# Layer norm's and modulation's scale and shift as one scale and shift per condition, on ScalarE

## What was changed

The norm's gain and bias and the modulation's scale and shift are put together ahead of time into one scale and one shift for each feature and condition (`dve_fuse`, on VectorE, before the first residual). In the three stages ScalarE then applies them straight to VectorE's product with 1/std, one operation for each condition, and rounds to `hi` itself; VectorE's and GpSimd's modulating operations go away there. The product with 1/std is now written to the residual's tile. What the residual needs, ALPHA times the normed tokens, is made from it afterwards by ScalarE, chunk by chunk (`act_normed_alpha`, with gain and bias multiplied by ALPHA in advance), in the feed-forwards one step later than before. The unread matmuls between the chunks of stages 1 and 2 become 2 calls' worth in place of 3. Counts of semaphores elsewhere follow.

```diff
-ada_used ada_copied ada_turned mod_read mod_made mod_lat mod_ctx mod_hi mod_lo
+ada_used ada_copied ada_turned mod_read mod_made fused mod_lat mod_ctx mod_hi mod_lo
...
+        FUSE = T(AUX, [P, 3, 8, 2])
...
+        FUSED = [(0, 3, 4), (1, 0, 1), (1, 3, 4)]
+        def dve_fuse(e):
+            def both_conditions(name, i):
+                o = col[name] + 8 * i
+                return PAR[:, o:o + 8].unsqueeze(2).broadcast_to([P, 8, 2])
+            def part(l, q):
+                return MOD[:, l, 16 * q:16 * q + 16].rearrange("p (c j) -> p c j", j=2)
+            e.wait_ge(s["mod_made"], 12)
+            for i, (l, shift, scale) in enumerate(FUSED):
+                dve_step(e.tensor_tensor(FUSE[:, i], part(l, scale), both_conditions("ln_b", i), ALU.mult))
+            e.wait_ge(s["dve_step"], n_dve)
+            for i, (l, shift, scale) in enumerate(FUSED):
+                dve_step(e.tensor_tensor(part(l, shift), part(l, shift), FUSE[:, i], ALU.add))
+                dve_step(e.tensor_tensor(part(l, scale), part(l, scale), both_conditions("ln_g", i), ALU.mult))
+            e.wait_ge(s["dve_step"], n_dve)
+            for name in ("ln_g", "ln_b"):
+                v = PAR[:, col[name]:col[name] + 24]
+                t = e.tensor_scalar(v, v, ALPHA, None, ALU.mult)
+                t.then_inc(s["fused"], 1)
+        def dve_modulate_normed(e, q, i, src, dst, rs, hi, lo, tmp, coming):
+            N = rs.shape[-1]
+            wait_emptied(e, ("rs", LN_R[i]))
+            for k in range(KD + 2):
+                if k >= 2:
+                    c = k - 2
+                    e.wait_ge(s["mod_hi"], 8 * q + c + 1)
+                    e.tensor_tensor(lo[:, c, :], tmp[c % 4][:, 0:N], hi[:, c, :].bitcast(F32), ALU.subtract
+                                    ).then_inc(s["mod_lo"], 1)
+                if k < KD:
+                    e.tensor_tensor(dst[:, k, :], src[:, k, :], rs, ALU.mult).then_inc(s["ln_t"], 1)
+                if k == 3:
+                    split_lo(e, wts.span[coming][0] + AHEAD - 1)
+        def act_modulate_normed(e, q, i, l, parts, n, hi, tmp, coming):
+            _, shift, scale = FUSED[i]
+            N = sum(sl.stop - sl.start for _, sl in parts)
+            e.wait_ge(s["fused"], 2)
+            for k in range(KD + 1):
+                if k < KD:
+                    e.wait_ge(s["ln_t"], sum(LN_N[:i]) + k + 1)
+                    if k >= 4:
+                        e.wait_ge(s["mod_lo"], 8 * q + k - 3)
+                    for j, sl in parts:
+                        t = e.activation(tmp[k % 4][:, sl], n[:, k, sl], ACT.Identity, bias=mod(l, shift, k, j),
+                                         scale=mod(l, scale, k, j))
+                    t.then_inc(s["mod_lat"], 1)
+                if k >= 1:
+                    c = k - 1
+                    e.wait_ge(s["mod_lat"], MODULATED[q] + c + 1)
+                    e.activation(hi[:, c, :], tmp[c % 4][:, 0:N], ACT.Copy).then_inc(s["mod_hi"], 1)
+                if k == 3:
+                    split_hi(e, wts.span[coming][0] + AHEAD)
+        MODULATED = [0, 8, 16, 24]
+        def act_normed_alpha(e, q, i, x):
+            e.wait_ge(s["mod_hi"], 8 * q + 8)
+            for c in range(KD):
+                t = e.activation(x[:, c, :], x[:, c, :], ACT.Identity, bias=pc("ln_b", 8 * i + c), scale=pc("ln_g", 8 * i + c))
+            t.then_inc(s["x_alpha"], 1)
         def pe_modulated(e, q):
             def ready(k):
                 if 1 <= q <= 2 and k:
-                    pe_busy(e, 3)
+                    pe_busy(e, 2)
                 e.wait_ge(s["mod_lo"], 8 * q + k + 1)
...
-        def act_ffn(e, l, N, src, uh, tmp):
+        def act_ffn(e, l, N, src, uh, tmp, alpha):
             st = ("fi", l)
             for c in range(KF + 2):
                 if c < KF:
                     for n in wts.span[st, 2 * c]:
                         split_hi(e, n + 1 + AHEAD)
-                if c == 0:
-                    e.wait_ge(s["mod_lo"], 8 * (2 * l + 2))
-                    act_alpha(e, src, 2 * l + 1)
+                if c == 1:
+                    alpha()
...
-            act_modulate(e, 1, TT, Hh, tmpF, (("fi", 0), 0), make=lambda c: act_layer_norm_out(
-                e, 0, c, TX, X, lambda c: pc("ln_b", c), lambda c: pc("ln_g", c)))
-            act_ffn(e, 0, TT, X[:], UH, tmpF)
+            act_modulate_normed(e, 1, 0, 0, BOTH, X, Hh, tmpF, (("fi", 0), 0))
+            act_ffn(e, 0, TT, X[:], UH, tmpF, lambda: act_normed_alpha(e, 1, 0, X[:]))
             act_fm(e, ("fo", 0), cols(0, 8), None)
             act_layer_norm(e, 1, TT, D, TX, SQ1, MU[:], RS[:])
-            act_modulate(e, 2, TT, Hh, tmpM, ("dkv", 0), make=lambda c: act_layer_norm_out(
-                e, 1, c, TX, X, lambda c: pc("ln_b", 8 + c), lambda c: pc("ln_g", 8 + c)))
-            e.wait_ge(s["mod_lo"], 24)
-            act_alpha(e, X[:, :, LAT], 2)
+            act_modulate_normed(e, 2, 1, 1, BOTH, X, Hh, tmpM, ("dkv", 0))
+            act_normed_alpha(e, 2, 1, X[:, :, LAT])
             act_mla_inputs(e)
             act_attention(e)
             act_fm(e, "ao", cols(0, 8), None)
             act_layer_norm(e, 2, TC, D, TL, SQL, MUL[:], RSL[:])
-            act_modulate(e, 3, TC, HLh, tmpG, (("fi", 1), 0), pool=False, make=lambda c: act_layer_norm_out(
-                e, 2, c, TL, XF, lambda c: pc("ln_b", 16 + c), lambda c: pc("ln_g", 16 + c)))
-            act_ffn(e, 1, TC, XF[:], UH1, tmpG)
+            act_modulate_normed(e, 3, 2, 1, HF, XF, HLh, tmpG, (("fi", 1), 0))
+            act_ffn(e, 1, TC, XF[:], UH1, tmpG, lambda: act_normed_alpha(e, 3, 2, XF[:]))
...
+            dve_fuse(e)
             dve_residual(e, 0, "mo", 0, 2, BOTH, TX, X)
             dve_layer_norm(e, 0, TT, D, TX, MU[:])
-            dve_modulate(e, 1, 0, 3, 4, X, TT, BOTH, Hh, Hl, tmpF, 5, normed_chunk(e, 0), (("fi", 0), 0),
-                         make=lambda c: dve_layer_norm_out(e, 0, c, TX, RS[:]))
+            dve_modulate_normed(e, 1, 0, TX, X, RS[:], Hh, Hl, tmpF, (("fi", 0), 0))
             dve_ffn(e, 0, TT, UH, UL, tmpF)
             dve_residual(e, 1, ("fo", 0), 0, 5, BOTH, TX, X)
             dve_layer_norm(e, 1, TT, D, TX, MU[:])
-            dve_modulate(e, 2, 1, 0, 1, X, TT, BOTH, Hh, Hl, tmpM, 8, normed_chunk(e, 1), ("dkv", 0),
-                         make=lambda c: dve_layer_norm_out(e, 1, c, TX, RS[:]))
+            dve_modulate_normed(e, 2, 1, TX, X, RS[:], Hh, Hl, tmpM, ("dkv", 0))
             dve_mla_inputs(e)
             dve_attention(e)
             dve_residual(e, 2, "ao", 1, 2, [(0, LAT)], TL, X)
             dve_layer_norm(e, 2, TC, D, TL, MUL[:])
-            dve_modulate(e, 3, 1, 3, 4, XF, TC, HF, HLh, HLl, tmpG, 11, normed_chunk(e, 2), (("fi", 1), 0),
-                         make=lambda c: dve_layer_norm_out(e, 2, c, TL, RSL[:]))
+            dve_modulate_normed(e, 3, 2, TL, XF, RSL[:], HLh, HLl, tmpG, (("fi", 1), 0))
...
-            pool_modulate(e, 1, 0, 3, 4, X, BOTH, tmpF, 5, normed_chunk(e, 0))
             e.wait_ge(s["w_used"], wts.end((("fo", 0), 7)))
             e.dma_start(C2[:], I["k_second"]).then_inc(s["c2"], 16)
-            pool_modulate(e, 2, 1, 0, 1, X, BOTH, tmpM, 8, normed_chunk(e, 1))
```

More of the change, by code:

```diff
@@ L1290, in program @@
         LN_R = [4, 5, 8, 9, 11]
+        LN_OUT = {3: 0, 4: KD}
         def pe_layer_norm(e, i, sq, N):
@@ L1330, in dve_layer_norm_out @@
             e.tensor_tensor(t[:, c, :], t[:, c, :], rs, ALU.mult).then_inc(s["ln_t"], 1)
-        def normed_chunk(e, i):
-            return lambda c: e.wait_ge(s["ln_out"], sum(LN_N[:i]) + c + 1)
         FCOLS = [((o + c * P, P),) for c in range(KF) for o in (0, FF)]
@@ L1819, in pool_second @@
                 e.dma_start(dst, I[n][0].rearrange("(k p) m -> p k m", p=P)).then_inc(s["cw"], 16)
-            e.wait_ge(s["ln_out"], sum(LN_N[:4]))
+            e.wait_ge(s["ln_out"], LN_OUT[3] + KD)
             e.memset(CIN[:, :, 0:30], 0.0).then_inc(s["zpad"], 1)
@@ L2195, in act_conformer @@
             yield
-            e.wait_ge(s["ln_out"], sum(LN_N))
+            e.wait_ge(s["ln_out"], LN_OUT[4] + 4)
             e.wait_ge(s["z_silu"], SILU[2])
@@ L2484, in act_second @@
             for c in range(KD):
-                e.wait_ge(s["ln_out"], sum(LN_N[:3]) + c + 1)
+                e.wait_ge(s["ln_out"], LN_OUT[3] + c + 1)
                 act_square(e, X_RMS[0], c, SQB[:, c, :], XB[:, c, :])
```

## What the kernel has to compute

```python
def _layer_norm(x, g, b):
    xf = x.astype(jnp.float32)
    mu = jnp.mean(xf, -1, keepdims=True)
    var = jnp.mean(jnp.square(xf - mu), -1, keepdims=True)
    return ((xf - mu) * lax.rsqrt(var + EPS)).astype(x.dtype) * g + b

def _modulate(x, shift, scale):
    return x * (1 + scale) + shift
...
    for i in range(DEPTH):                 # DEPTH = 2; the first mixer is an mLSTM, the second an attention
        need_ctx = i < DEPTH - 1
        ...
        ml = _modulation(c, ada_w[i], ada_b[i])                # six vectors of 1024 for the latent
        mc = _modulation(c_ctx[None, :], ada_w[i], ada_b[i])   # six for the context
        hl = _modulate(x, ml[0], ml[1])
        hc = _modulate(xc, mc[0], mc[1])
        ...
        x = _layer_norm(ALPHA * x + ml[2] * yl, ln_g[i, 0], ln_b[i, 0])
        f = _conv_ffn(_modulate(x, ml[3], ml[4]), ffn_w_in[i], ffn_conv_w[i], ffn_conv_b[i], ffn_w_out[i])
        x = _layer_norm(ALPHA * x + ml[5] * f, ln_g[i, 1], ln_b[i, 1])
        if need_ctx:
            xc = _layer_norm(ALPHA * xc + mc[2] * yc, ln_g[i, 0], ln_b[i, 0])
            fc = _conv_ffn(_modulate(xc, mc[3], mc[4]), ffn_w_in[i], ffn_conv_w[i], ffn_conv_b[i], ffn_w_out[i])
            xc = _layer_norm(ALPHA * xc + mc[5] * fc, ln_g[i, 1], ln_b[i, 1])
```

## Baseline

| | before |
|---|---|
| time, median of 3 executions (lowest to highest) | 2165.5 us (2164.33 to 2169.82) |
| the profiled execution: its own time, its span | 2167.7 us, 2166.0 us |
| granted TensorE clock over the span | 0.961 |
| TensorE busy | 2005.3 us, 93% |
| VectorE busy | 983.8 us, 45% |
| ScalarE busy | 808.4 us, 37% |
| GpSimd busy | 136.9 us, 6% |
| TensorE's share of the chain that ended last | 80% (VectorE 11%, ScalarE 5%) |
| line 346 (`pe_busy` and others like it), TensorE | 596 matmuls, 75.4 us |

### Profiler output for the unedited kernel

One profiled execution on the slowest core, in us unless ns is written; L12 is line 12 of the kernel. 1 busy time (PEld: TensorE's weight loads), 2 busy tenths in 40 slices (PEclk: granted clock), 3 DMA queues, 4 the chain that ended last, 5 costly groups with the idle time before them and its releaser, 6 DMA issues.

```text
span 2166.0 us, 29898 instructions
## 1 busy us (share of the span) xinstructions
PE 2005.3 (93%) x12467; PEld 1638.0 (76%) x12467; DVE 983.8 (45%) x1674; ACT 808.4 (37%) x1376; POOL 136.9 (6%) x237
## 2 busy tenths in 40 slices
PE   4999999999998878999999999999999996889898
PEld 2777799987775556878888887867899985678766
DVE  2325411233222674264444225344676469655663
ACT  1324322233222233153333214444554353555464
POOL 6210000000101100010000001000000000000000
PEclk7999999999999889999999999999999998889999
DMA  8665444544552102313332331232465653235311
GB/s 254 212 196 152 140 157 146 153 140 118 165 155 89 39 20 59 97 49 98 97 97 83 100 90 53 59 76 78 127 185 171 192 158 98 68 78 129 98 40 40
DMA packets 360358, 246.70 MB, mean 114 GB/s; under 512 B 28199, under 2 KB 344085, under 8 KB 360224
## 3 DMA queue, kind: packets, MB, share of 16 engines
q1 hardware_dynamic: 342288, 186.51, 29.9%
q0 software_dynamic: 17616, 58.09, 8.6%
q10 hardware_dynamic: 320, 0.20, 0.0%
HBM read 239.50 MB, written 5.24 MB: 113 GB/s over the span
## 4 chain that ended last, share of the span: by engine, by line
PE 80%; DVE 11%; ACT 5%; DMA 2%; issue 2%; POOL 0%; SPq 0%; ACTq 0%; DVEq 0%; POOLq 0%
PE bank L429 19%; PE bank L431 18%; PE bank L430 18%; PE bank L492 4%; PE bank L493 4%; PE bank L494 4%; PE bank L612 2%; PE bank L1154 2%; DVE t L1855 2%; PE bank L1034 1%; DVE t L391 1%; ACT t L1319 1%; DVE t L1910 1%; DMA t<-in_ada_w 1%; PE bank L1264 1%
## 5 line engine op out<-in xcount | busy, mean ns | idle before, releaser
L429 PE MATMUL bank<-t,t 128*128 128x512 f32 (+1 forms) x2308 | 812.2, 352 | 21.9 <-DVE t L676 9.7
L430 PE MATMUL bank<-t,t 128*128 128x512 f32 (+1 forms) x2308 | 786.3, 341 | 0.0
L431 PE MATMUL bank<-t,t 128*128 128x512 f32 (+1 forms) x2308 | 786.3, 341 | 0.0
L391 DVE TENSOR_TENSOR t<-t,t 128x1024 fp32r<-128x1024 f32 (+3 forms) x358 | 412.6, 1161 | 558.1 <-ACT t L382 557.8
L382 ACT ACTIVATE t<-t 128x1024 fp32r<-128x1024 f32 (+3 forms) x358 | 360.3, 1008 | 787.5 <-PE bank L431 578.5
L429 PEld LDWEIGHTS bank<-t,t 128*128 128x128 f32 x2308 | 441.6, 191 | 112.8 <-issue 53.4
L431 PEld LDWEIGHTS bank<-t,t 128*128 128x128 f32 x2308 | 441.7, 191 | 49.1
L430 PEld LDWEIGHTS bank<-t,t 128*128 128x128 f32 x2308 | 442.5, 192 | 48.0 <-issue 2.9
L492 PE MATMUL bank<-t,t 128*128 128x256 f32 (+1 forms) x672 | 196.4, 292 | 5.9 <-DVE t L771 4.0
L493 PE MATMUL bank<-t,t 128*128 128x256 f32 (+1 forms) x672 | 192.1, 286 | 0.0
L494 PE MATMUL bank<-t,t 128*128 128x256 f32 (+1 forms) x672 | 191.9, 286 | 0.0
(11 more groups left out here) (308 smaller groups left out, 1712.5 us busy)
## 6 DMA issues: line engine op xcount, KB each, us to landing
t<-in_ffn_w_in SPq DMA_DIRECT2D x88, 512.0 KB, 3.8
t<-in_ada_w POOLq DMA_DIRECT2D x80, 512.0 KB, 4.2
t<-in_m_w_v SPq DMA_DIRECT2D x32, 512.0 KB, 4.6
t<-in_m_w_qk SPq DMA_DIRECT2D x32, 512.0 KB, 4.9
t<-in_ffn_w_out SPq DMA_DIRECT2D x32, 512.0 KB, 3.9
t<-in_e_w_in SPq DMA_DIRECT2D x28, 512.0 KB, 3.8
t<-in_o_w_in SPq DMA_DIRECT2D x18, 512.0 KB, 4.0
t<-in_ada_w SPq DMA_DIRECT2D x16, 512.0 KB, 6.5
```

The costliest lines, as they stand in the source:

```text
L391: e.tensor_tensor(wlo[wts.part[n]][:, 0:m], raw[wts.slot[n]][:, 0:m], whi[wts.part[n]][:, 0:m].bitcast(F32), ALU.subtract).then_inc(s["w_s ...
L429: e.matmul(o, wh[:, k, :], hi(kk), start=kk == 0, stop=False, skip_group_check=True)
L430: e.matmul(o, wh[:, k, :], lo(kk), start=False, stop=False, skip_group_check=True)
L431: t = e.matmul(o, wl[:, k, :], hi(kk), start=False, stop=kk == K - 1, skip_group_check=True)
```

## Forecast, written ahead of the run

TensorE sets the time but waits in three stages behind a layer norm; savings of 3.1 + 3.1 + 4.5 = 10.7 us give 2155 us. The prediction was 2155.5 us, range 2150 to 2162.

## Timing with the edit

The edit cost 0.88% of the run time.

The changed kernel takes 2185.9 us (median of 8 executions, 2176.7 to 2195.3), the kernel before 2166.5 us beside it (2163.0 to 2173.5). The ratio is 1.0088 with a 95% interval of 1.0069 to 1.0107: slower by about 19 us, where 10 us less had been forecast. Over the eight executions the time is longer where the granted TensorE clock is lower, from 2176.7 us at 0.959 to 2195.3 us at 0.950. The profiled execution has a span of 2193.6 us and a granted clock of 0.950, against 2166.0 us and 0.961 before.

A forecast was written before the change was run, and what follows sets the result against it.

The forecast's parts named there:

- What bounds the kernel: Whole run: TensorE sets the time but waits in the three stages behind a layer norm; only these move the end.
- seven steps from 1.9 to about 1.57: Stage 1, chunk time after the change: seven steps save 2.3 us, of about 3.1 us there; the same in stage 2.
- VectorE is the limit: Stage 1 before the change: VectorE's three operations, 1.98 us in sum, start almost without gaps and set about 1.9 us a chunk.
- about 0.9: Stage 3, chunk time after the change, from 1.42 us: ScalarE needs 0.51 and at most 0.40; the stage saves 4.5 us.
- The sums of work: Stage 1, work per chunk after the change: ScalarE at most 1.63 us, estimated at 1.55; VectorE 1.57 or less.
- 3.1, 3.1 and 4.5: Savings forecast for stages 1, 2 and 3 in us, from shorter chunks and the shorter way through first and last chunk.
- The rival that was named: Later ALPHA products delay ScalarE's weight splitting: 14 us if none hidden, 2169 us; slower by over 0.3% had chance 0.06.
- The fusing ahead of time: Before the stages: eleven tiny operations beside TensorE's work with weights split three blocks ahead, should cost nothing.

## Looking back

### Why the prediction was wrong

The main cause, shown by moving one operation: in the changed kernel VectorE's and ScalarE's queues form a ring that turns once for each chunk, 2.97 us a turn where a chunk took 1.90 us before. With VectorE's low part put one chunk later in its queue, and nothing else touched, a chunk takes 1.51 us and the kernel 2158.1 us: 27.9 us less than as changed, and 0.42% faster than before the change (ratio 0.9958, 0.9944 to 0.9972).

The ring reads off the two queues. VectorE does the low part of chunk k-2 and then the product of chunk k with 1/std; ScalarE does scale and shift of chunk k and then rounds chunk k-1. So the rounding of k-2 releases its low part (0.69 us), behind which stands the product of k (0.69), which releases scale and shift of k (1.09), behind which stands the rounding of k-1 (0.61): 3.08 us by durations, 2.97 measured since a next operation starts a little ahead of the end of the last. One turn gives one chunk. Before the change the low part stood one chunk further behind the product, so the turn through it (0.61 + 0.89 + 0.41 + 0.68 + 0.81 = 3.40 us) gave two chunks, 1.70 us each. The change shortened this turn and made it serve half as many chunks.

The kernel before had a ring too, and that is where its 1.90 us came from, as its trace shows and no run tried: ScalarE's gain and bias of a chunk (0.81) release VectorE's modulation of it (0.41), behind which stands the product of the next chunk with 1/std (0.68), which releases the next gain and bias. That is 1.90 us a turn and one chunk a turn. In stage 1 the modulation began at 946.68 us, just behind the end of gain and bias at 946.65, while the low part ahead of it in VectorE's queue had ended at 946.60; so VectorE waited, if only a little. In stage 3 both engines stood idle in each chunk of the steady part, VectorE 0.33 us and ScalarE 0.51 (kernel before; lines 1319 gain and bias, 685 modulation, 1330 product):

```profile
1527.25 0.60 ACT L1319 ACTIVATE t<-t,t 128x256 f32<-128x256 f32 x1 [0.51 <-DVE t L1330]
...
1527.88 0.41 DVE L685 TENSOR_SCALAR t<-t,t 128x256 f32<-128x256 f32 x1 [0.33 <-ACT t L1319]
...
1528.21 0.42 DVE L1330 TENSOR_TENSOR t<-t,t 128x256 f32<-128x256 f32 x1
...
1528.66 0.60 ACT L1319 ACTIVATE t<-t,t 128x256 f32<-128x256 f32 x1 [0.51 <-DVE t L1330]
```

The change removed this ring with the modulation, as it was meant to, and let the longer one through the low part set the chunk.

- What bounds the kernel, TensorE waiting for these chunks in three stages, was right: most of the difference was made there. From the copy of 1/std to the dense matmuls the stages took 19.0, 19.0 and 13.7 us before and 26.2, 24.6 and 14.7 after, 13.8 us more in sum (one execution each).
- The step that failed is "seven steps from 1.9 to about 1.57": for the chunk after the change it took the larger of the two engines' sums of work, which holds only where neither waits for the other. Here VectorE idled 1.68 us and ScalarE 1.36 us in every chunk, and the chunk took 2.97 us. The same view lay behind "VectorE is the limit" for stage 1 before: its three operations come to 1.98 us, close to the 1.90 measured, but it was the ring above that set it. The same step failed for stage 3, where about 0.9 was forecast and 1.73 measured (0.60 + 0.40 + 0.42 + 0.42 = 1.84 by durations).
- The sums of work themselves were nearly right. With VectorE's low part one chunk later a chunk took 1.51 us where 1.57 was forecast, and 0.87 in stage 3 where 0.9 was; the stages save 3.2, 3.2 and 4.8 us against before, where 3.1, 3.1 and 4.5 were forecast. That is 11.3 us in the stages of one execution; by the medians that kernel saved 8.5 us, and its 2158.1 us lie inside the forecast range of 2150 to 2162.
- The rival that was named, ALPHA's products holding up the splitting of weights, did not come: from the dense start behind stage 1 (955.89 before, 965.05 after) to the copy of 1/std of stage 2 (1327.95 and 1337.09) the kernel took 372.06 us before and 372.04 after, with the later ALPHA in it. Behind stages 2 and 3, the changed kernel with more unread matmuls, which has the same later ALPHA, took 173.4 us to the next stage and 631.6 us to the end, where the kernel before took 173.8 and 631.6.
- The fusing ahead of time shows no cost, as forecast: the copy of 1/std of stage 1 came at 934.88, 938.85 and 939.60 us in the three kernels that have it, and at 936.89 and 937.77 in the two that have not, so any cost is below this scatter.
- TensorE's clock fell to 1.2 GHz in the changed kernel's stages, but that is not the main loss: with the low part later and the unread matmuls as few, the clock stayed at 2.4 GHz in all three stages; and with enough unread matmuls to keep it there through stages 1 and 2 of the changed kernel, it still took 2185.5 us. Taking away a third of the unread matmuls in the kernel before changed nothing (ratio 1.0004, 0.9995 to 1.0014).

What stays open: the stages explain 13.8 of about 19 us. With more unread matmuls they explain most of it: in its profiled execution (2184.0 us) that kernel lost 16.3 us against the kernel before, 14.0 of them in the three stages and 2.7 ahead of stage 1, and elsewhere the two agree within 0.4 us. In the profiled execution of the changed kernel, whose time (2195.3 us) is the longest of its eight, another 9.2 us went between stages 2 and 3, where the clock was low at the start of the attention:

```profile
1444.00:1448.00 4.00, 4.00 (x5) 0.50 0.00 0
...
1456.00:1460.00 4.00, 4.00 (x7) 0.50 0.01 2
```

With more unread matmuls there was no such fall there in the profiled execution, and yet the median was no better. The granted clock over the span was 0.950 to 0.959 in the changed kernel's eight executions, against 0.960 to 0.963 before and 0.959 to 0.963 with more unread matmuls. So some of the last 5 us of the median may be the clock's, at places outside the stages, but the 2185.5 us with more unread matmuls speak against it; whether the change makes such falls likelier no run here separates.

### What to carry to other kernels

When work moves between two engines whose queues are served in order, write down both queues and follow the waits around until they close: the time of a chunk is the larger of each engine's work and of the turn divided by the chunks that it advances. Here the same operations gave 2.97 or 1.51 us a chunk, by whether the low part stood two or three chunks behind. A repeated idle time on both engines at once (1.68 and 1.36 us) is the sign of such a ring, and the cheap trial is to put the consumer one chunk later; here the four buffers that hold the chunks in between left room for it. The kernel before showed the sign already, in its stage 3 (0.33 and 0.51 us): such a ring is best looked for before the forecast. The Trainium skill's page "Perfetto Trace Analysis", section "Optimization Strategy", gives the method: find the gaps on the engine that matters and the semaphore and instruction that end them; in this trace that leads from TensorE to the low part, to the rounding, and back to VectorE.

### What the runs showed of the hardware

VectorE's low part of 512 columns took 0.89 us in the steady part of stage 1 before, beside GpSimd's modulation, and 0.69 us in the stages of every kernel without it. In the kernel before the last two chunks show the passage, as GpSimd's last operation ends at 953.14 us:

```profile
952.44 0.70 POOL L699 TENSOR_SCALAR t<-t,t 128x256 f32<-128x256 f32 x1 [0.68 <-ACT t L1319]
...
952.89 0.78 DVE L676 TENSOR_TENSOR t<-t,t 128x512 fp32r<-128x512 f32 x1
...
953.89 0.69 DVE L676 TENSOR_TENSOR t<-t,t 128x512 fp32r<-128x512 f32 x1 [0.22 <-ACT t L709]
```

The forecast had used 0.89 as the most that it could be. The Trainium skill's page "VectorE: DVE Perf Modes", in its section on the TRN2 errata, gives (N + 151) / 0.96 ns for a float32 addition of two tensors, 691 ns at 512 columns; the trace agrees for this subtraction where GpSimd is still (691 ns median in the changed kernel). The Trainium skill's page "SBUF — State Buffer", section "SBUF: two separate sides", says that a VectorE operation with two SBUF inputs and a GpSimd operation shut each other out for a whole instruction; here the subtraction, which began in the last 0.36 us of a GpSimd record, grew by 0.20 us, and the product with 1/std, also of two inputs, began inside a GpSimd record and stayed at 0.68. In that case GpSimd's own operation was the longer one: 1.22 us with such a product inside its record, and 0.70 for the last chunk, where there is none (0.69 in stage 2). That fits one waiting for the other; for how long either holds the other out the rows do not show.
